# Waits of the transfers, split means, and block differences on Pool in a feed-forward stage

**Profiler page.** How to read it: one execution, slowest core, us unless ns; L and a number is a source line. 1 busy time by engine, 2 the same in 40 slices (tenths; PEclk the granted TensorE clock), 3 DMA queues, 4 the chain that set the end, 5 groups by cost and what they waited for, 6 DMA issues and landing times.

```text
span 2462.7 us, 42437 instructions
## 1 busy us (share of the span) xinstructions
PE 2354.0 (96%) x17149; PEld 2301.6 (93%) x17149; DVE 1493.0 (61%) x2477; ACT 918.7 (37%) x1921; POOL 688.8 (28%) x655
## 2 busy tenths in 40 slices
PE   5899999989999999999899999999799999999998
PEld 4899999989998799999889999999699999999998
DVE  7777787756575274544365554457866666654546
ACT  5433333334454142332332322235533333343444
POOL 1565666630011020000200200014445454431100
PEclk7999999999999999999999999999999999999999
DMA  3444444467653452121242533124122222255655
GB/s 132 148 146 150 141 139 147 146 212 239 202 187 105 155 197 69 57 65 61 67 137 103 170 116 129 44 69 132 56 88 69 87 78 78 78 171 169 200 160 176
DMA packets 210171, 312.61 MB, mean 127 GB/s; under 512 B 12309, under 2 KB 143637, under 8 KB 209464
## 3 DMA queue, kind: packets, MB, share of 16 engines
q1 hardware_dynamic: 193080, 246.20, 30.9%
q0 software_dynamic: 16896, 63.70, 7.8%
HBM read 237.63 MB, written 72.23 MB: 126 GB/s over the span
## 4 chain that ended last, share of the span: by engine, by line
PE 45%; DVE 2%; ACT 1%; DMA 1%; issue 1%; POOL 0%; SPq 0%; DVEq 0%; ACTq 0%
PE ps L423 9%; PE ps L424 9%; PE ps L425 9%; PE ps L1446 6%; PE ps L1447 6%; PE ps L1448 6%; DMA blend_late_l<-pool_out 0%; DMA blend_late_l<-mem_out 0%; PE ps L3172 0%; PE ps L1198 0%; DVE ul_full L530 0%; DVE ul L2968 0%; DVE ul L526 0%; DVE blend_late_l L2733 0%; DVE blend_rights L526 0%
## 5 line engine op out<-in xcount | busy, mean ns | idle before, releaser
L423 PE MATMUL ps<-uh,stream_high 128*128 128x352 f32 (+1 forms) x1392 | 458.1, 329 | 12.6 <-DVEq L3010 7.0
L424 PE MATMUL ps<-uh,stream_low 128*128 128x352 f32 (+1 forms) x1392 | 446.8, 321 | 0.0
L425 PE MATMUL ps<-ul,stream_high 128*128 128x352 f32 (+1 forms) x1392 | 445.1, 320 | 0.0
L423 PEld LDWEIGHTS ps<-uh,stream_high 128*128 128x128 f32 x1392 | 263.2, 189 | 23.4 <-issue 20.6
L424 PEld LDWEIGHTS ps<-uh,stream_low 128*128 128x128 f32 x1392 | 263.1, 189 | 1.7 <-issue 1.0
L425 PEld LDWEIGHTS ps<-ul,stream_high 128*128 128x128 f32 x1392 | 263.0, 189 | 0.0
L1475 ACT ACTIVATE ffn_part<-ps 128x258 f32<-128x258 f32 x264 | 101.4, 384 | 388.2 <-PE ps L1448 355.3
L1548 DVE TENSOR_TENSOR ffn_part<-ffn_part,ps 128x258 f32<-128x258 f32 x352 | 146.7, 417 | 138.8 <-PE ps L1448 91.4
L1446 PE MATMUL ps<-uh,stream_high 128*128 128x258 f32 x704 | 200.8, 285 | 9.7 <-ACT ffn_part L1475 9.7
L1446 PE MATMUL ps<-uh,ffn_lefts_h 128*128 128x258 f32 x704 | 199.5, 283 | 7.4 <-ACT ffn_part L1475 4.4
L1447 PE MATMUL ps<-uh,ffn_lefts_l 128*128 128x258 f32 x704 | 199.0, 283 | 0.0
(11 more groups left out here) (386 smaller groups left out, 6572.9 us busy)
## 6 DMA issues: line engine op xcount, KB each, us to landing
stream_raw<-in_w_in SPq DMA_DIRECT2D x25, 1024.0 KB, 5.4
stream_raw<-in_w_gate SPq DMA_DIRECT2D x22, 1024.0 KB, 5.4
stream_raw<-in_w_up SPq DMA_DIRECT2D x22, 1024.0 KB, 6.8
stream_raw<-in_w_down SPq DMA_DIRECT2D x88, 256.0 KB, 3.2
ffn_right_raw<-ffn_rows SPq DMA_DIRECT2D x77, 258.0 KB, 3.2
ffn_rows<-ffn_hid SPq DMA_DIRECT2D x22, 516.0 KB, 4.3
ffn_rows<-x SPq DMA_DIRECT2D x22, 516.0 KB, 5.1
ffn_hid_out<-ffn_hid SPq DMA_DIRECT2D x44, 258.0 KB, 2.4
```

Of the source, the lines that this page charges most:

```text
L423: pe.matmul(out, w_high, a_high, start=first, stop=False)
L424: pe.matmul(out, w_low, a_high, start=False, stop=False)
L425: return pe.matmul(out, w_high, a_low, start=False, stop=last)
```

**Old kernel.**

| what | value |
|---|---|
| median of 3 runs | 2459.88 us (2459.63 to 2461.87) |
| profiled execution: own time, span | 2464.46 us, 2462.7 us |
| PE busy over the span | 2354.0 us, 96% |
| DVE, ACT, POOL busy | 1493.0, 918.7, 688.8 us (61%, 37%, 28%) |
| landing of a 1024 KB load of gate, up weights (median) | 5.4, 6.8 us |
| one gating product on Pool (L1638, 128x258) | 1014 ns |
| PE busy in 240 to 260 us, 260 to 280 us | 18.08, 20.00 us |
| PE busy, granted clock in 780 to 800 us | 16.49 us, 0.83 |

**Task.**

```python
def rms_norm(x, g):
    xf = x.astype(jnp.float32)
    xf = xf * lax.rsqrt(jnp.mean(xf * xf, axis=-1, keepdims=True) + EPS)
    return xf.astype(x.dtype) * g

def swiglu(h, wg, wu, wd):
    return (jax.nn.silu(h @ wg) * (h @ wu)) @ wd          # wg, wu: 1024 x 2816; wd: 2816 x 1024

def ffn_half(x, g, wg, wu, wd):
    return x + 0.5 * swiglu(rms_norm(x, g), wg, wu, wd)

    # per layer
    x = ffn_half(x, g_ffn1[l], w1_gate[l], w1_up[l], w1_down[l])
    u = rms_norm(x, g_mix[l])
    p = u @ w_in                                          # then three branches, merge
    ...
    x = ffn_half(x, g_ffn2[l], w2_gate[l], w2_up[l], w2_down[l])
```

**Change tried.** The first feed-forward stage's SP program is rewritten: after it has asked for the next side's weights it waits until they have landed, and only then loads the pieces of the down weights and stores rows, differences and sums. The block differences move from DVE to Pool, and DVE waits for them before it writes `hid` again. Three of the four loads that bring x back come at later steps of the down projection. At the seam three of the four means are taken before the second unit of the next projection and the fourth before the third unit, and the reciprocals are made two before the first and two before the second scaling.

```diff
@@ -738,25 +738,22 @@
         gp.tensor_tensor(self.sums[:, 3, :], self.raw[:, 1, low], self.sums[:, 1, :], ALU.subtract
                          ).then_inc(self.summed, 1)
 
-    def vector(self, dve, p, j, n, hid, hid_ready, rights):
+    def differ(self, gp, p, j, hid, hid_ready, rights):
 
         at = 3 * (2 * p + j)
         d = self.diffs
-        if n == 0:
-            dve.wait_ge(*hid_ready)
-            if p == 0:
-                dve.wait_ge(self.x_stored, 16)
-                dve.wait_ge(rights.gained_act, 4 * K2)
-            else:
-                dve.wait_ge(self.diffs_stored[j], 16 * p)
-            dve.tensor_tensor(d[:, j, 0:2, :], hid[:, j, 1:4:2, :], hid[:, j, 0:2, :],
-                              ALU.subtract).then_inc(self.differed, 1)
-        if n == 1:
-            dve.wait_ge(self.differed, at + 1)
-            dve.tensor_tensor(d[:, j, 2, :], hid[:, j, 3, :], d[:, j, 0, :], ALU.subtract).then_inc(self.differed, 1)
-        if n == 2:
-            dve.wait_ge(self.differed, at + 2)
-            dve.tensor_tensor(d[:, j, 3, :], hid[:, j, 2, :], d[:, j, 2, :], ALU.subtract).then_inc(self.differed, 1)
+        gp.wait_ge(*hid_ready)
+        if p == 0:
+            gp.wait_ge(self.x_stored, 16)
+            gp.wait_ge(rights.gained, 4)
+            gp.wait_ge(rights.gained_act, 4 * K2)
+        else:
+            gp.wait_ge(self.diffs_stored[j], 16 * p)
+        gp.tensor_tensor(d[:, j, 0:2, :], hid[:, j, 1:4:2, :], hid[:, j, 0:2, :], ALU.subtract).then_inc(self.differed, 1)
+        gp.wait_ge(self.differed, at + 1)
+        gp.tensor_tensor(d[:, j, 2, :], hid[:, j, 3, :], d[:, j, 0, :], ALU.subtract).then_inc(self.differed, 1)
+        gp.wait_ge(self.differed, at + 2)
+        gp.tensor_tensor(d[:, j, 3, :], hid[:, j, 2, :], d[:, j, 2, :], ALU.subtract).then_inc(self.differed, 1)
 
 
 class Rounds:
@@ -768,7 +765,7 @@
     APART = 4
     LEAD = 4
     PIECE_AT = 5
-    X_AT = (None, 14, 20, 44)
+    X_AT = (None, 17, 29, 50)
 
     def __init__(self, st, m, pieces):
         self.m, self.pieces = m, pieces
@@ -982,16 +979,24 @@
             pe.wait_ge(self.low, before)
         if u == 1:
             pe.wait_ge(self.low, before + HO)
+        if u == 1:
+            pe.wait_ge(self.summed, before - 2)
+            for b in range(3):
+                self.mean(pe, b)
         if u == 2:
-            pe.wait_ge(self.summed, before - 2)
-            for b in range(4):
-                j, n = divmod(b, 2)
-                if (j, n) == (1, 0):
-                    pe.wait_ge(self.late_summed, HO)
-                pe.matmul(self.m.ps[:, self.BANKS[b], 0:QW], self.m.mean[:, :], self.m.rstd[:, columns(n, j)],
-                          start=True, stop=True).then_inc(self.meaned, 1)
+            pe.wait_ge(self.late_summed, HO)
+            self.mean(pe, 3)
         if u == 3:
             pe.wait_ge(self.rooted, 4)
+
+    def quarter_of(self, b):
+
+        j, n = ((0, 0), (0, 1), (1, 1), (1, 0))[b]
+        return columns(n, j)
+
+    def mean(self, pe, b):
+        pe.matmul(self.m.ps[:, self.BANKS[b], 0:QW], self.m.mean[:, :], self.m.rstd[:, self.quarter_of(b)],
+                  start=True, stop=True).then_inc(self.meaned, 1)
 
     def scalar(self, act):
         for o, n, js in self.LATE:
@@ -1000,9 +1005,8 @@
         for i, (o, n, js) in enumerate(self.LATE):
             act.activation(self.late_sq[:, i, :], self.m.x[:, o, columns(n, js[0])], ACT.Square).then_inc(self.late_squared, 1)
         for b in range(4):
-            j, n = divmod(b, 2)
             act.wait_ge(self.meaned, b + 1)
-            act.activation(self.m.rstd[:, columns(n, j)], self.m.ps[:, self.BANKS[b], 0:QW], ACT.Sqrt,
+            act.activation(self.m.rstd[:, self.quarter_of(b)], self.m.ps[:, self.BANKS[b], 0:QW], ACT.Sqrt,
                            bias=self.m.eps[:, :]).then_inc(self.rooted, 1)
 
     def vector(self, dve):
@@ -1016,12 +1020,16 @@
             late = self.m.rstd[:, columns(0, 1)]
             dve.tensor_tensor(late, late, self.late_sq[:, i, :], ALU.add).then_inc(self.late_summed, 1)
 
-    def vector_inverts(self, dve, chunks):
-        for b in range(4):
-            j, n = divmod(b, 2)
-            dve.wait_ge(self.rooted, b + 1)
-            dve.reciprocal(self.m.rstd[:, columns(n, j)], self.m.rstd[:, columns(n, j)]).then_inc(self.inverted, 1)
-            dve.wait_ge(self.inverted, b + 1)
+    def vector_invert(self, dve, b):
+        dve.wait_ge(self.rooted, b + 1)
+        at = self.quarter_of(b)
+        dve.reciprocal(self.m.rstd[:, at], self.m.rstd[:, at]).then_inc(self.inverted, 1)
+        dve.wait_ge(self.inverted, b + 1)
+
+    def vector_before(self, dve, n):
+
+        for b in {0: (0, 1), 1: (2, 3)}.get(n, ()):
+            self.vector_invert(dve, b)
 
 
 class Finish:
@@ -1389,34 +1397,42 @@
                     out = hid_out[:, 2 * i + row, j * HALF:(j + 1) * HALF].rearrange("p (n c) -> p n c", n=2)
                     sp.dma_start(out, hid[:, j, 2 * row:2 * row + 2, :]).then_inc(hid_stored[j], 16)
 
+            def pieces_beside(q):
+                p = q // 2
+                lefts.arrived(sp, min(q + 1, SIDES - 1))
+                if q % 2 == 0:
+                    if q:
+                        store(p - 1, 1)
+                        pieces.store_diffs(sp, p - 1, 1)
+                        pieces.store_sums(sp, p - 1)
+                    return
+                pieces.load(sp, p, rights)
+                store(p, 0)
+                if q == SIDES - 1:
+                    sp.wait_ge(product_done, done(q, 0, ALL - 1))
+                    for s in range(down.RING):
+                        down.load(sp, s)
+                pieces.store_diffs(sp, p, 0)
+                if q == SIDES - 1:
+                    store(p, 1)
+
             for q in range(SIDES):
                 if q + 1 < SIDES:
                     lefts.load(sp, q + 1)
                     if pieces and q == 0:
                         pieces.store_x(sp)
-                    if pieces and q and q % 2 == 0:
-                        pieces.store_diffs(sp, q // 2 - 1, 1)
-                        pieces.store_sums(sp, q // 2 - 1)
-                    if pieces and q % 2:
-                        pieces.load(sp, q // 2, rights)
                 elif then is not None:
                     sp.wait_ge(lefts.ready, ALL * SIDES)
                     stream.load(sp, stream.base, *then)
-                if finish and q == SIDES - 1:
+                if pieces:
+                    pieces_beside(q)
+                    continue
+                if q == SIDES - 1:
                     finish.sync_first(sp, (lefts.ready, ALL * SIDES))
-                if pieces and q == SIDES - 1:
-                    pieces.load(sp, q // 2, rights)
                 if q % 2:
                     store(q // 2, 0)
-                    if pieces:
-                        pieces.store_diffs(sp, q // 2, 0)
                     if q == SIDES - 1:
-                        if finish:
-                            finish.sync_second(sp, (product_done, done(q, 0, ALL - 1)))
-                        else:
-                            sp.wait_ge(product_done, done(q, 0, ALL - 1))
-                            for s in range(down.RING):
-                                down.load(sp, s)
+                        finish.sync_second(sp, (product_done, done(q, 0, ALL - 1)))
                     store(q // 2, 1)
             if finish:
                 finish.sync(sp)
@@ -1557,6 +1573,7 @@
                 if n == 0 and i and not up:
                     if pieces:
                         dve.wait_ge(pieces.rows_stored[j], 16 * i)
+                        dve.wait_ge(pieces.differed, 3 * (2 * (i - 1) + j + 1))
                     else:
                         dve.wait_ge(hid_stored[j], 32 * i)
                 if n == 1:
@@ -1575,10 +1592,6 @@
                     dve.wait_ge(product_done, done(q, j, 6))
                     scale(2, bank(g, 4), None, 3)
 
-            def differ(g, n):
-                i, j = g // 4, g % 2
-                pieces.vector(dve, i, j, n, hid, (taken, TAKES * (g + 1)), rights)
-
             if which == G_FFN1:
                 dve.wait_ge(m.bias_stored, 16)
             prepare = rights.vector_steps(dve, 0)
@@ -1593,8 +1606,6 @@
                         if prepare and rest and n == 3:
                             dve.wait_ge(rest.norm.meaned, NCH)
                         take(q, j, n)
-                        if pieces and n in (0, 2, 4) and group(q, j) and (group(q, j) - 1) // 2 % 2:
-                            differ(group(q, j) - 1, n // 2)
                         if prepare:
                             whole_step(prepare)
                         if prepare and rest and n == ALL - 1:
@@ -1608,8 +1619,6 @@
                 finish.vector_all(dve, 2)
                 return
             down.vector(dve, 2)
-            for n in range(3):
-                differ(2 * SIDES - 1, n)
```

(17 more changed lines are left out.)

**Predicted.** PE was taken to bound the kernel, so only its gaps could be won: 15 us for the pairs plus 5 us at the seam, 20 us, less a little for Pool slowing DVE, gave 2442 us, range 2434 to 2457.

**After the run.** New time over old: 0.9899, so faster.

The changed kernel took 2435.96 us, median of 4 runs (2434.96 to 2436.31), against 2460.75 us (2459.63 to 2461.87) for the kernel before: ratio 0.9899, 95% interval 0.9881 to 0.9916, about 25 us less. Its profiled execution has a span of 2434.4 us.

What follows compares the result with a forecast made beforehand.

Steps and rivals of the forecast that it cites:

- main mechanism: Gate and up products: stores held back until the up weights land, expected some 1.8 us sooner, shortening PE's part-copy waits.
- The term for the pairs: Gate and up products: PE's waits for the part copy shrink about 1.5 us per pair over 10 pairs, 15 us.
- The risk that the row store keeps DVE waiting: Start of the next half: DVE waits, Pool's extra work delays its sums; about 2470 us, chance of slower 0.08.
- The seam, 5 us: Seam: two reciprocals before the first scaling remove PE's 3.5 us wait and some 1.5 us of slow matmuls.
- Pool's work beside the weights: Gate and up pairs: the differences cost Pool about 4 us a time, which fits before the weights land.

**Why the prediction was right, and what it missed.**

The forecast was 2442 us with a range of 2434 to 2457; the kernel took 2435.96 us, near the range's fast end. Direction and main mechanism held; one term of the sum was missing. The two terms that it had, 15 us for the pairs and 5 us for the seam, measured 12.6 and 5.7 us alone, 18.3 us together. The rest of the 25 us was not in the forecast; that the result still lay inside the range, 2 us from its end, is owed to the range's width.

**The main cause of the gain is that the stores beside the up weights' load, above all the row store, now wait until the weights have landed.** With these waits alone the kernel was 12.6 us faster (interval 8.4 to 16.7 us), half of the 25 us. In the pair looked at, PE's gap at the last product of the group fell from 1.29 to 0.77 us, and one of 0.63 us ahead of it went. With the row store of each pair's second half put back ahead of the weights the changed kernel lost 10.2 us, and its pairs took 42.5 us instead of 41.5.

**The term for the pairs, 1.5 us each, 15 us in all.** A pair went from 42.84 to 41.47 us in the two profiles, 1.4 us, and the first mark, the moment when all gate and up operands are made, moved by 13.9 us. But two other kernels with the same program up to that mark reached it 4.6 and 5.3 us sooner than the profiled kernel before, and the waits alone measured 12.6 us. So the term was right in kind and up to a few us too large. The path foretold was that Pool's third weight sum reaches ACT sooner because the weights land 1.8 us sooner. They reached Pool 2.1 us sooner (5.21 us after the asking, not 7.34; by the medians of ten sides 1.8 to 2.2 us sooner). What was not foreseen is a second share of 0.9 us: Pool's three sums took 3.79 instead of 4.70 us, because DVE now stands still beside them. Nor was it foreseen that DVE, late by that stand, then sets what is left of the gap.

**The risk that the row store keeps DVE waiting.** It was named as the way to a slower kernel. It happened: DVE stands 3.4 to 3.9 us in every pair until the store has landed. The gain outweighs it, but it is not free. DVE works without a pause from that landing until PE's gap at the last product of the group. In the three kernels whose row store comes behind the weights, 30 pairs in all, a longer stand goes with a longer gap: 3.44 us with 0.59 us, 4.76 us with 1.35 us (correlation 0.9). How much of the gap would go with DVE free earlier is open, since DVE would then work beside Pool's sums again. That has its price: a DVE operation of 128x512 from SBUF took 0.68 us where Pool was idle and 1.44 us beside Pool's sums, and these took 1.75 and 1.74 us instead of 1.29 and 1.28. The Trainium skill, "SBUF — State Buffer", section "SBUF: two separate sides", calls the port pair that the two engines share an exclusive lock, which a DVE operation with two SBUF inputs and a GpSimd operation that reads SBUF contend for. The trace agrees in that both get slower side by side, with the numbers just given; whether one of them stands wholly still meanwhile, as the same section of the Trainium skill has it, these rows do not show.

**The seam, 5 us.** Right. Alone it made the kernel 5.7 us faster (interval 3.2 to 8.1 us), and the stretch behind it is 5.3 us shorter in the changed kernel. PE's wait of 3.51 us for the first scaling is gone.

**Pool's work beside the weights, taken as harmless.** The differences were priced at about 4 us a time; in the pair shown they took 3.2 us of Pool and ended 2.6 us before the up weights were there. Right together with the waits: with the differences back on DVE the gate and up products ended at the same time (502.5 us against 502.7). The move is no source of gain there. Alone it gave 1.5 us, within its interval of no change, with a further small gap per pair.

**The step that failed** is that the sum had two terms, the pairs and the seam. The stretch of the last side and the down projection was read as unchanged, although the same diff moved its loads, and it gave 9.1 us in the profiles. Two causes were shown. First, the down projection's first loads had stood in SyncE's queue behind a store that waited for DVE, and DVE made its differences at PE's pace; PE stood 5.9 us for them. Moving these loads ahead of the store, alone, made the kernel 6.9 us faster (interval 4.4 to 9.4 us), 3.4 to 5.3 us of it in the profiles' stretch from the first mark to the end of the down projection, the rest being the spread of the first mark and of the stretch behind. Moving the differences to Pool alone also shortened the gap (to 0.7 us, with 2.1 us at a later step). Second, the x load of step 14 had gone out ahead of that step's operands and cost PE 2.1 us; with it and DVE's differences put back into the changed kernel, a wait of 1.9 us returned and the stretch was 4.4 us longer, of which that wait and the slower clock behind it are an estimated 3.6 us. The two waits of PE stood in the same list of waits from which the pairs' 36.6 us were read, as 6.2 and 2.1 us.

The parts add up: 12.6 (waits), 6.9 (order of the loads) and 5.7 us (seam) make 25.2 us, against about 25 us measured. This leaves nothing for the late x loads, whose 2 to 4 us are inside the intervals of the others; that the sum comes out so closely is in part luck.

**What to carry to other kernels.**

When a large load feeds a chain that PE will wait for, hold back the stores that nobody needs soon until the load has landed; and look which one matters, as here one store of 516 KB made most of the difference. Read an issuing queue as a line in which every entry waits for the one ahead: a load that is urgent must not stand behind a store that waits for an engine working at another's pace. When a store is held back, look also at the engine that waits for its landing: here DVE stood for it, and then set what was left of PE's gap. And when a diff touches a queue's program, price every row of the waits list in the stretches it touches, the small ones too: the stretch with two rows of 6.2 and 2.1 us gave a third of this gain (9.1 of 28.3 us in the profiles).

**What the runs showed of the hardware.**

- A store moved by a few us changed two engines at once. With the store behind the load, DVE stood still and Pool's 128x512 sums took 1.28 us; with the store ahead, DVE worked beside them and they took 1.75 us.
- The clock did not follow the length of a gap alone. A gap of 3.20 us in the kernel with the waits alone, at the x load, left PE's granted clock at 1.00 in the 20 us slices on both sides. At the same place a gap of 2.08 us in the kernel before left it at 1.00 too, but one of 1.88 us in the changed kernel with differences and x loads put back took it down to 0.50 (1.2 GHz) in the slice of 2 us from 556 us. The wait at the second mark was 1.96 us before, with the clock at 1.00 behind it; in the changed kernel it was 1.95 us, and the next twelve matmuls took 0.47 to 0.49 us where 0.32 is usual.
- The same program does not always take the same time for the same pairs. Up to the first mark three kernels with identical instructions took 516.6, 512.0 and 511.3 us, and the 22 runs of the kernel before spread from 2457.5 to 2466.0 us. Gaps of 0.35 and 0.63 us at the same product of the same pair show it.
